# Attention step of a hybrid streaming encoder layer: the transposes of a tile's weights put ahead of an older tile's value sums in TensorE's queue

## The chip, the cores and the metric

The kernel runs on one core of one Trainium2 chip. TensorE does the matrix products and the transposes, VectorE and ScalarE take the results out of its banks (PSUM) and do the elementwise work, GpSimd does a few powers, and SyncE issues the DMAs. Each engine works through its own queue in program order, and they meet at semaphores. The metric is the device time of one execution in microseconds (us).

## The reference

One encoder layer is computed for a prompt of 1024 frames and, with the same weights, for a sample of 32 frames that has 256 cached ones behind it. One input projection gives the inputs of two mixers, and their outputs are merged:

```
h = rmsnorm(x, g_in) @ w_in           # split: dq, dk, dv, dg, gq, gk, gv, gg, ga, mg
# differential attention, per head, with a mask over chunks of 64 frames
p = softmax(q k^T * DK ** -0.5 + mask)           # for both halves of q and k
a = p[:, :, 0] - lam * p[:, :, 1]                # the combined weights
oa = a @ v
# gated linear attention (GLA), a recurrence over the frames
oa = rmsnorm(oa) * (1 - lam_init) * silu(da_gate)
ob = rmsnorm(ob) * silu(gla_gate)
x + (g_a * (oa @ w_branch_a) + g_b * (ob @ w_branch_b)) @ w_out
```

There are four attention heads with 64 columns in each half of q and k and 128 in v, and everything is in float32. The part that matters here is `a` and `a @ v`, per head and per tile of 128 queries.

## The kernel before

The frames are cut into nine tiles: eight of 128 (the prompt) and one of 32 (the sample). `stage_list` writes out by hand one list of stages, in order. Every engine's program walks through that same list and, for each stage, does its own part of it, or nothing where it has none. So the place of a stage in the list sets where its work stands in the queue of each engine that has a part in it, and how the counts of the shared banks run (`pt_before` for the transposes' bank, `po_before`, `n_pofree` and `n_oa` for the sums' bank).

The layer is done in this order: the rows of x are normed and transposed; the projection runs as units (24 matmuls each: 8 blocks of rows by 3 products of high and low halves, for a third of the frames), first for GLA with its recurrence between; then head by head the attention, whose steps have the remaining units of the projection (the next head's gate, the merge gates) as filling; then the merge and the output product.

`step(h, i, units, more)` (from L194) writes one step of the attention of head h. A step works on four tiles at once, so that each tile goes through the kernel over four steps:

- `aS` of tile i: the scores of both halves on TensorE into the score banks (L1460, the mask L1464). VectorE takes the maxima (L1168, L1171) and ScalarE the exponentials (L897).
- `aN` of tile i-3: VectorE norms the output (L1160).
- `aV` of tile i-2, the value sums: TensorE multiplies the transposed weights by v into the one sums' bank `out_bank` (L1492); VectorE takes them out (L1192) and makes a scaled copy (L1195, L1196). TensorE waits for ScalarE's copy of that tile's transposed weights and for the bank to be free.
- `aX` of tile i-1, part 0: TensorE transposes up to four blocks of the combined weights into the one `transpose_bank` (L1477); ScalarE copies them out (L911). TensorE waits for the combined weights (semaphore `weights_combined`) and for the bank to be free.
- the units of the step (heads 0 to 2 have one in each step, head 3 has six in nine steps), with the splits of weights into halves (ScalarE L551, VectorE L555) and the products of the gates (stage `silu`, VectorE L1040).
- `aX` of tile i-1, part 1, for tiles with over four blocks.
- `aO` of tile i-3: TensorE transposes the normed output into the sums' bank (L1500), VectorE multiplies it by the gate (L1212).
- `aC` of tile i: VectorE combines the two softmaxes into the weights (L1179, L1180, and L1183, which ends it and releases `aX` of the next step).
- `aQ` of tile i-2: the sum of squares of its output (ScalarE L918, VectorE L1203 and L1204, GpSimd L962).

TensorE has parts in aS, aV, aX and aO alone; ScalarE in aS, aX and aQ; VectorE in aN, aS, aC, aV, aQ and aO; GpSimd in aQ. After the nine tiles of a head three more steps bring its last tiles to their end: for heads 0 to 2 they stand between the units of the next head's q and k, for head 3 between the splits of the two branches (L880, L1152) that the merge reads.

Of the kernel before, what the change touches and what calls it, by code (L numbers as in the profile page):

```python
# [59 lines left out]
def groups(nt):  # L60

    return [range(b, min(b + 4, nt)) for b in range(0, nt, 4)]


def key_tiles(i):

    if i < TT:
        return [(P * k, P, k) for k in range(i + 1)]
    return [(0, DEC, TT), (DEC, P, TT + 1), (DEC + P, P, TT + 2)]
# [40 lines left out]
def stage_list(tiles):  # L110

    at = {(k, i): t for t, (k, i, _) in enumerate(tiles)}
    stages = []

    later = []

    def whole(kind, i):

        for th in range(3):
            unit(kind, i, th)  # L120

    def flush():
        while later:
            stages.append(later.pop(0))

    def unit(kind, i, th):
        t = at[kind, i]
        if th == 0:
            stages.append(("split", t + 1))
        if later and kind in ("mg", "dg"):  # L130
            stages.append(later.pop(0))
        stages.append(("unit", t, th))
        if later:
            stages.append(later.pop(0))
        if th == 2:
            if kind in ("gg", "dg"):
                stages.append(("silu", t))
            elif kind in ("gv", "dv", "dk"):
                later.extend(("tokens", t, q) for q in range(3))
            elif kind == "dq":  # L140
                stages.append(("cload", i))
            elif kind == "mg":
                stages.append(("mgout", t))

    def fillers(units, steps, late=0.0):

        out, done = [], 0
        weight = [1 + late * n for n in range(steps)]
        for n in range(steps):
            upto = round(len(units) * sum(weight[:n + 1]) / sum(weight))  # L150
            out.append(units[done:upto])
            done = upto
        return out


    for what in X_ORDER:
        if isinstance(what, int):
            stages.append(("x", what))
            if what in (2, 3):
                stages.append(("split", what - 2))  # L160
        else:
            stages.append(("unit",) + what)
    stages.insert(-1, ("split", 2))
    stages.append(("la",))
    mg = 0
    for j in range(2):
        if j:
            whole("gk", j)
        whole("gq", j)
        for e in range(2):  # L170
            whole("gv", 2 * j + e)
        for e in range(2):
            whole("gg", 2 * j + e)
        flush()
        fill = fillers([("mg", mg + e, th) for e in range(MG_GLA) for th in range(3)], NTT)
        mg += MG_GLA

        stages.append(("gE", j, 0))
        for c in range(NTT):
            stages.append(("gL", j, c))  # L180
            if c:
                stages.append(("gN", j, c - 1))
            if c + 1 < NTT:
                stages.append(("gE", j, c + 1))
            for u in fill[c]:
                unit(*u)
            if c:
                stages.append(("gT", j, c - 1))
            stages.append(("gO", j, c))
        stages.append(("gN", j, NTT - 1))  # L190
        stages.append(("gT", j, NTT - 1))
    stages.append(("obout",))

    def step(h, i, units, more=()):  # L194


        def ok(n):
            return 0 <= n < NTT
        gr = len(groups(len(key_tiles(i - 1)))) if ok(i - 1) else 0
        if ok(i):  # L200
            stages.append(("aS", h, i))
        if ok(i - 3):
            stages.append(("aN", h, i - 3))
        if ok(i - 2):
            stages.append(("aV", h, i - 2))
        if ok(i - 1):
            stages.append(("aX", h, i - 1, 0))
        for u in units:
            unit(*u)
        stages.extend(more)  # L210
        if gr == 2:
            stages.append(("aX", h, i - 1, 1))
        if ok(i - 3):
            stages.append(("aO", h, i - 3))
        if ok(i):
            stages.append(("aC", h, i))
        if ok(i - 2):
            stages.append(("aQ", h, i - 2))

    for h in range(H):  # L220
        whole("dq", h)
        if h:
            step(h - 1, NTT, [])
            step(h - 1, NTT + 1, [("dk", h, 0)])
            stages.append(("cache", h))
            step(h - 1, NTT + 2, [("dk", h, 1)])
            unit("dk", h, 2)
        else:
            stages.append(("cache", h))
            whole("dk", h)  # L230
        whole("dv", h)
        units = []
        if h == 0:
            whole("dg", 0)
        if h + 1 < H:
            units += [("dg", h + 1, th) for th in range(3)]
        more = MG_ATT[h]
        units += [("mg", mg + e, th) for e in range(more) for th in range(3)]
        mg += more
        fill = fillers(units, NTT, LATE[h])  # L240
        for i in range(NTT):
            if h == H - 1 and i == NTT - 2:
                stages.append(("bload", 0))
                stages.append(("bload", 1))
            step(h, i, fill[i])
            if i == 1:
                flush()

    stages.append(("bload", 2))
    stages.append(("split", len(tiles) + 1))  # L250
    pieces = [("bsplit", n) for n in range(NBS - 1)]
    pieces[1:1] = [("bload", 3)]
    for i, n in enumerate(TAIL):
        if i == 2:
            stages.append(("merge", 0))
        step(H - 1, NTT + i, [], pieces[:n])
        del pieces[:n]
    stages.append(("bsplit", NBS - 1))
    return stages
# [1306 lines left out]
```

## Time and profile before

| | us |
|---|---|
| timed runs, median of 3 | 1085.87 |
| lowest and highest | 1085.56, 1087.32 |
| the profiled execution | 1081.79 |
| its span, first to last instruction | 1080.0 |

| engine | busy us | share of the span |
|---|---|---|
| TensorE (PE) | 992.2 | 92% |
| VectorE (DVE) | 485.1 | 45% |
| ScalarE (ACT) | 328.7 | 30% |
| GpSimd (POOL) | 50.1 | 5% |

Busy time is what the profiler records for the instructions of an engine; overlapping matmuls count once. The mean granted clock of TensorE over the span is 0.964 of full speed. A row of a timeline gives the start from the span's begin in us, the duration in us, the engine, the line of the kernel, the operation, what it writes and reads, the shape and the number of like instructions in a row; in square brackets stands how long the engine had been idle before it, where that is over 0.15 us, and which instruction ended the wait.

### The profile page before, as it was taken

The numbers are of one execution on the slowest core, as the hardware profiler recorded it, in microseconds if no ns is written. First come the engines' busy times: TensorE is split into PE (matmuls) and PEld (weight loads), VectorE is DVE, ScalarE is ACT, GpSimd is POOL, SyncE is SP. The second block draws the span as 40 slices with busy tenths as digits, with TensorE's granted clock in tenths as the row PEclk, the third lists the DMA queues.
The fourth block names the chain that finished last, engine by engine and source line by source line (L and its number), as shares of the span: only waits on it lengthen the run. The fifth ranks groups of instructions, "written<-read, shape, count | busy, mean of one in ns | idle before, by whom it ended". The sixth has DMA issues, their size and how long they took to land.

```text
span 1080.0 us, 15277 instructions
## 1 busy us (share of the span) xinstructions
PE 992.2 (92%) x6204; PEld 914.9 (85%) x6204; DVE 485.1 (45%) x1107; ACT 328.7 (30%) x775; POOL 50.1 (5%) x77
## 2 busy tenths in 40 slices
PE   2889999999999999999999899999999789979997
PEld 1889988898989888898899789888987679978884
DVE  3630166661026765105731573257236666563222
ACT  4442422221232222124532442335233522222010
POOL 2200000000000000000000000000000000000000
PEclk9999989999998999999999999999999979999999
DMA  6202101112110111520121113111322264423321
GB/s 213 83 21 59 42 1 41 40 40 84 40 42 5 37 40 41 177 80 20 41 69 50 50 41 89 40 41 40 89 61 80 62 196 147 153 67 120 108 78 68
DMA packets 86167, 75.51 MB, mean 70 GB/s; under 512 B 3681, under 2 KB 77810, under 8 KB 85970
## 3 DMA queue, kind: packets, MB, share of 16 engines
q1 hardware_dynamic: 86098, 74.54, 22.3%
q8 instruction: 49, 0.80, 0.3%
q14 instruction: 20, 0.16, 0.0%
HBM read 54.81 MB, written 19.73 MB: 69 GB/s over the span
## 4 chain that ended last, share of the span: by engine, by line
PE 83%; DVE 10%; ACT 3%; issue 2%; DMA 1%; SPq 0%; POOL 0%; POOLq 0%; ACTq 0%; DVEq 0%
PE proj_bank L1279 15%; PE proj_bank L1280 15%; PE proj_bank L1281 15%; PE score_banks L1279 6%; PE score_banks L1280 6%; PE score_banks L1281 6%; PE score_banks L1403 4%; PE out_bank L1492 4%; PE score_banks L1460 3%; DVE gla_scores L1117 2%; PE transpose_bank L1477 1%; DMA x_rows<-in_x_prompt 1%; PE transpose_bank L1365 1%; DVE q_decayed L1074 1%; DVE decays L1077 1%
## 5 line engine op out<-in xcount | busy, mean ns | idle before, releaser
L1279 PE MATMUL proj_bank<-x_hi,w_hi 128*128 128x352 f32 x1080 | 364.6, 338 | 3.8 <-ACT gla_q L802 3.0
L1280 PE MATMUL proj_bank<-x_lo,w_hi 128*128 128x352 f32 x1080 | 353.4, 327 | 0.0
L1281 PE MATMUL proj_bank<-x_hi,w_lo 128*128 128x352 f32 x1080 | 353.3, 327 | 0.0
L1279 PEld LDWEIGHTS proj_bank<-x_hi,w_hi 128*128 128x128 f32 x1080 | 209.6, 194 | 6.0 <-ACT gla_q L802 3.3
L1280 PEld LDWEIGHTS proj_bank<-x_lo,w_hi 128*128 128x128 f32 x1080 | 209.6, 194 | 0.0
L1281 PEld LDWEIGHTS proj_bank<-x_hi,w_lo 128*128 128x128 f32 x1080 | 208.5, 193 | 0.0
L555 DVE TENSOR_TENSOR w_lo<-w_raw,w_hi 128x1024 fp32r<-128x1024 f32 x53 | 64.8, 1223 | 162.1 <-ACT w_hi L551 162.1
L897 ACT ACTIVATE probs<-score_banks,softmax_stats 128x128 f32<-128x128 f32 (+8 forms) x72 | 51.2, 712 | 76.3 <-DVE softmax_stats L1171 72.5
L1168 DVE TENSOR_REDUCE softmax_stats<-score_banks 128x1 f32<-128x128 f32 (+8 forms) x72 | 51.5, 715 | 50.3 <-PE score_banks L1464 50.2
L1279 PE MATMUL score_banks<-branches_hi,w_hi 128*128 128x352 f32 x192 | 64.4, 335 | 2.3 <-DVE branches_lo L1152 2.3
L1279 PE MATMUL score_banks<-w_out_hi,mixed_hi 128*128 128x512 f32 (+2 forms) x160 | 60.4, 377 | 5.6 <-DVE w_out_lo L555 5.6
L1280 PE MATMUL score_banks<-branches_lo,w_hi 128*128 128x352 f32 x192 | 63.1, 328 | 0.0
L1281 PE MATMUL score_banks<-branches_hi,w_lo 128*128 128x352 f32 x192 | 62.8, 327 | 0.0
L1281 PE MATMUL score_banks<-w_out_hi,mixed_lo 128*128 128x512 f32 (+2 forms) x160 | 60.1, 376 | 0.0
L1280 PE MATMUL score_banks<-w_out_lo,mixed_hi 128*128 128x512 f32 (+2 forms) x160 | 60.1, 376 | 0.0
L551 ACT ACTIVATE w_hi<-w_raw 128x1024 fp32r<-128x1024 f32 x53 | 55.7, 1051 | 0.0
L812 ACT ACTIVATE feature_stage<-proj_bank 128x352 f32<-128x352 f32 x48 | 22.3, 464 | 106.0 <-PE proj_bank L1281 106.0
L1492 PE MATMUL out_bank<-da_v,probsT 128*128 128x128 f32 (+2 forms) x312 | 46.3, 294 | 5.2 <-DVE branch_out L1212 4.6
L1403 PE MATMUL score_banks<-q_decayed,decays 64*128 64x64 f32 (+1 forms) x488 | 49.7, 275 | 0.0
L1403 PEld LDWEIGHTS score_banks<-q_decayed,decays 64*128 64x128 f32 (+1 forms) x488 | 49.0, 192 | 0.0
L1492 PEld LDWEIGHTS out_bank<-da_v,probsT 128*128 128x128 f32 (+2 forms) x312 | 38.4, 192 | 11.1 <-ACT probsT L911 5.3
L1265 DVE SCALAR_TENSOR_TENSOR branch_out<-score_banks,branch_out 128x512 f32<-128x512 f32 (+1 forms) x18 | 12.4, 690 | 71.4 <-PE score_banks L1281 69.6
(159 smaller groups left out, 1236.6 us busy)
## 6 DMA issues: line engine op xcount, KB each, us to landing
w_raw<-in_w_in SPq DMA_DIRECT2D x45, 512.0 KB, 4.4
merge_tanh_scratch<-feature_stage SPq DMA_DIRECT2D x16, 528.0 KB, 3.1
feature_stage<-merge_tanh_scratch SPq DMA_DIRECT2D x8, 528.0 KB, 4.4
merge_tanh<-merge_tanh_scratch SPq DMA_DIRECT2D x8, 528.0 KB, 4.1
x_rows<-in_x_prompt SPq DMA_DIRECT2D x8, 512.0 KB, 4.8
branch_out<-in_x_prompt SPq DMA_DIRECT2D x8, 512.0 KB, 3.6
out<-branch_out SPq DMA_DIRECT2D x8, 512.0 KB, 2.6
gla_branch_scratch<-branch_out SPq DMA_DIRECT2D x1, 2112.0 KB, 7.3
```

Source lines behind the costliest of these rows:

```text
L551: nc.scalar.activation(halves(w)[0], raw_slot(w), ACT.Copy).then_inc(s_whi, 1)
L555: nc.vector.tensor_tensor(halves(w)[1], raw_slot(w), halves(w)[0].bitcast(F), ALU.subtract).then_inc(s_wlo, 1)
L812: nc.scalar.activation(FT[ft_no[t] % NFT][:, cols], bank, ACT.Tanh, scale=0.5).then_inc(s_uout, 1)
L897: nc.scalar.activation(pm[0:n, 0:nk], SC[0:n, 2 * m:2 * m + 2, :].rearrange("p b c -> p (b c)")[:, 0:nk], ACT.Exp, bias=sm[0:n, s % 4, 2 + ...
L1117: last = nc.vector.tensor_tensor(out, out, ML[0:n, :, l, 0:n // 2].rearrange("p e (b w) -> p e b w", w=half), ALU.add)
L1168: link(nc.vector.reduce_max(mm[:, m:m + 1], SC[0:n, 2 * m:2 * m + 2, :].rearrange("p b c -> p (b c)")[:, 0:nk], axis=AX.X))
L1279: nc.tensor.matmul(out, wh, xh, start=first, stop=False)
L1280: nc.tensor.matmul(out, wh, xl, start=False, stop=False)
L1281: return nc.tensor.matmul(out, wl, xh, start=False, stop=last)
L1403: last = nc.tensor.matmul(SC[0:n, 2 + e, 64 * l:64 * l + n // 2], g["E"][k % 2][r, l, 0:n], second(g["QE"][k % 2][r, l, :], l, n), start=T ...
L1460: done[m] = nc.tensor.matmul(SC[0:n, 2 * m + b, 0:w], t_["Q"][h % 2][r, tok(i)], t_["K"][h % 2][r, cc], start=True, stop=not masked)
L1492: last = nc.tensor.matmul(PO[0:n, 0:DV], t_["AT"][s % 2][0:w, e, 0:n], t_["V"][h % 2][0:w, vt, :], start=e == 0, stop=e == len(kt) - 1)
```

## The change

In `step` the stage `aX` of tile i-1, part 0, is put ahead of the stage `aV` of tile i-2. Nothing else is changed.

```diff
@@ -201,10 +201,10 @@
             stages.append(("aS", h, i))
         if ok(i - 3):
             stages.append(("aN", h, i - 3))
+        if ok(i - 1):
+            stages.append(("aX", h, i - 1, 0))
         if ok(i - 2):
             stages.append(("aV", h, i - 2))
-        if ok(i - 1):
-            stages.append(("aX", h, i - 1, 0))
         for u in units:
             unit(*u)
         stages.extend(more)
```

## Rows read from the trace of the kernel before

**Rows 1.** The page: busy time by engine, and the chain that ended last by engine.
```profile
PE 992.2 (92%) x6204; PEld 914.9 (85%) x6204; DVE 485.1 (45%) x1107; ACT 328.7 (30%) x775; POOL 50.1 (5%) x77
...
PE 83%; DVE 10%; ACT 3%; issue 2%; DMA 1%; SPq 0%; POOL 0%; POOLq 0%; ACTq 0%; DVEq 0%
```

**Rows 2.** TensorE's waits, 487 to 875 us: total us, times, longest us.
```profile
PE transpose_bank L1477 <- DVE probs L1183: 5.1, 4, 1.4
```

**Rows 3.** Timeline, head 0, steps 3 and 4, TensorE and VectorE.
```profile
504.85 0.71 PE L1492 MATMUL out_bank<-da_v,probsT 128*128 128x128 f32 x4
...
506.26 0.62 DVE L1183 SCALAR_TENSOR_TENSOR probs<-probs,softmax_stats,probs 128x384 f32<-128x384 f32 x1
...
506.93 0.55 PE L1477 MATMUL transpose_bank<-ident,probs 128*128 128x128 f32 x3 [1.37 <-DVE probs L1183]
...
510.88 1.23 DVE L555 TENSOR_TENSOR w_lo<-w_raw,w_hi 128x1024 fp32r<-128x1024 f32 x1 [0.95 <-ACT w_hi L551]
...
512.02 0.34 DVE L1212 SCALAR_TENSOR_TENSOR branch_out<-out_bank,branch_norm_gains,da_gate 128x128 f32<-128x128 f32 x1
...
512.78 0.75 DVE L1183 SCALAR_TENSOR_TENSOR probs<-probs,softmax_stats,probs 128x512 f32<-128x512 f32 x1
512.79 0.94 PE L1492 MATMUL out_bank<-da_v,probsT 128*128 128x128 f32 x6
```

**Rows 4.** Timeline, head 0, step 5.
```profile
518.98 0.89 DVE L1183 SCALAR_TENSOR_TENSOR probs<-probs,softmax_stats,probs 128x640 f32<-128x640 f32 x1
...
519.76 1.16 PE L1492 MATMUL out_bank<-da_v,probsT 128*128 128x128 f32 x8
```

**Rows 5.** Timeline, head 0, steps 7 and 8.
```profile
534.40 1.15 DVE L1183 SCALAR_TENSOR_TENSOR probs<-probs,softmax_stats,probs 128x896 f32<-128x896 f32 x1
...
535.23 1.61 PE L1492 MATMUL out_bank<-da_v,probsT 128*128 128x128 f32 x12
...
541.58 0.35 DVE L1212 SCALAR_TENSOR_TENSOR branch_out<-out_bank,branch_norm_gains,da_gate 128x128 f32<-128x128 f32 x1 [1.89 <-PE out_bank L1500]
...
542.07 1.83 PE L1492 MATMUL out_bank<-da_v,probsT 128*128 128x128 f32 x14
...
542.34 1.28 DVE L1183 SCALAR_TENSOR_TENSOR probs<-probs,softmax_stats,probs 128x1024 f32<-128x1024 f32 x1
```

**Rows 6.** Timeline of TensorE, head 0, step 9, without the units.
```profile
560.07 1.95 PE L1492 MATMUL out_bank<-da_v,probsT 128*128 128x128 f32 x16
561.94 0.32 PE L1477 MATMUL transpose_bank<-ident,probs 32*32 32x32 f32 x3
562.50 0.30 PE L1500 MATMUL out_bank<-ident,da_out_normed 128*128 128x128 f32 x1 [0.23 <-issue]
```

**Rows 7.** Timeline, head 3, steps 8 and 9.
```profile
849.28 1.28 DVE L1183 SCALAR_TENSOR_TENSOR probs<-probs,softmax_stats,probs 128x1024 f32<-128x1024 f32 x1
849.51 2.90 PE L1492 MATMUL out_bank<-da_v,probsT 128*128 128x128 f32 x14
...
857.86 2.05 PE L1492 MATMUL out_bank<-da_v,probsT 128*128 128x128 f32 x16 [0.64 <-ACT probsT L911]
...
858.00 0.51 DVE L1183 SCALAR_TENSOR_TENSOR probs<-probs,softmax_stats,probs 32x288 f32<-32x288 f32 x1
...
861.10 0.30 PE L1500 MATMUL out_bank<-ident,da_out_normed 128*128 128x128 f32 x1 [0.93 <-DVE da_out_normed L1160]
```

**Rows 8.** Timeline of TensorE, single waits in heads 1, 2 and 3.
```profile
597.61 0.27 PE L1365 MATMUL transpose_bank<-ident,feature_stage 128*32 128x128 f32 x1 [1.46 <-ACT probsT L911]
...
701.21 0.27 PE L1365 MATMUL transpose_bank<-ident,feature_stage 128*32 128x128 f32 x1 [1.46 <-ACT probsT L911]
...
824.13 0.30 PE L1500 MATMUL out_bank<-ident,da_out_normed 128*128 128x128 f32 x1 [1.72 <-DVE da_out_normed L1160]
```

**Rows 9.** Projection's instructions by stretch: us, PE, weight loads, ACT, clock, DMA.
```profile
597.90:601.10 3.20, 3.20 (x22) 3.20 (x22) 0.00 (x0) 1.00 0.58 166
701.70:704.90 3.20, 3.20 (x13) 3.20 (x12) 0.00 (x0) 0.50 0.65 173
```

## The prediction, made before the changed kernel was run

> **What bounds the kernel now.** I read the page first. TensorE is busy for 92% of the span, and the chain of waits that ended last runs over it for 83% and over VectorE for 10% [rows 1]. So a microsecond that TensorE idles is a microsecond of the result, unless a later wait of TensorE swallows it; VectorE and ScalarE only matter where they release TensorE. The list of TensorE's waits over the attention stretch comes second: the moved instructions, L1477, waited for the combined weights of L1183 four times, 5.1 us in all [rows 2]. The other 32 tiles' first transposes did not wait for them, and the question is why. The timeline answers it.
>
> I call step i of a head the call step(h, i). TensorE does there: scores of tile i (aS), value sums of tile i-2 (aV, L1492), first transposes of tile i-1 (aX, L1477), one projection unit of some 4 us, second transposes, and the transpose of the output of tile i-3 (aO, L1500). The weights of tile i-1 that aX needs are made by VectorE (aC, ending with L1183) at the end of step i-1, behind its work on that step's aO (L1212). So they come up to two microseconds after TensorE has moved on to the scores of step i. The value sums stand in that hole: they need only tile i-2, whose transposed weights ScalarE had long written. In step 8 of head 0 the sums run from 542.07 and the weights are done at 542.34 + 1.28 = 543.62 [rows 5]; the sums of 14 matmuls fill just that time, and TensorE doesn't idle.
>
> **What the change moves.** No instruction is added or removed. On ScalarE, VectorE, GpSimd and SyncE nothing moves either: a program on ScalarE has no case for aV, one on VectorE none for aX, GpSimd looks at neither and SyncE issues no DMA for them. The counts of the transposes' bank and of the sums' bank are kept apart, so all wait values stay as they are. Only TensorE's queue changes: the one to four transposes stand ahead of the sums, and their wait for the weights now has the sums, the unit and all that follows queued behind it.
>
> The cost of a step is how long the weights come after the time at which TensorE has issued its scores, which is where the sums start today. Where it waited before, the transposes started 0.05 us after the end of L1183 (506.26 + 0.62 = 506.88, then 506.93) [rows 3], and I add that.
>
> - Step 2: the weights are ready before the scores; nothing.
> - Step 3: weights at 506.88, sums from 504.85, and TensorE already waited 1.37 us behind the sums. VectorE was held there by the product of the next head's gate (stage silu), which hangs on the unit before and not on this step. The transposes stay at 506.93, idle time becomes 2.08 us, and the sums (506.93 - 1.37 - 504.85 = 0.71 us) go behind: +0.71.
> - Step 4: weights at 512.78 + 0.75 = 513.53, sums from 512.79: 0.79 late. TensorE comes here 0.71 us later than before, and VectorE doesn't: it was in the split L555 until 512.11 and began L1212 with no idle time [rows 3]. So the bounds are 0.08 (VectorE stays) and 0.79 (it moves along); I take 0.2, near the first, since L1212 was held by L555 and not by TensorE.
> - Step 5: 518.98 + 0.89 + 0.05 against 519.76: 0.15. VectorE comes to it from aO, as in step 8 below, so it moves with TensorE and the lateness stays [rows 4]. Step 6 has the same shape and a little less; 0.1.
> - Step 7: 534.40 + 1.15 + 0.05 against 535.23: 0.37 [rows 5], of which I keep 0.3.
> - Step 8: 542.34 + 1.28 + 0.05 against 542.07: 1.60. The scores of the short tile (32 rows) give no cover, L1183 is at its longest, and VectorE had idled 1.89 us until aO released it [rows 5]. It will do so again: +1.60.
> - Step 9 (the next head's start): the weights are long there. Sums run from 560.07 for 1.95 us, then the small transposes (0.32 us), then aO, which waits 0.23 us for VectorE to empty the sums' bank [rows 6]. Those transposes are the cover of that wait; ahead of the sums they leave it open. A gain is out, since aO comes behind both anyway; bounds 0 and 0.32, of which I take 0.2.
>
> A head: 0.71 + 0.2 + 0.15 + 0.1 + 0.3 + 1.6 + 0.2 = 3.26. Heads 0 to 2 have the same work in each step, and in the timeline their rows repeat those of head 0 at the same distances: three times, 9.8 us.
>
> Head 3 has units in only six of its nine steps, and waits that swallow. Step 4's few tenths vanish in the 1.72 us that the next instruction waits anyway [rows 8]. Step 8: 849.28 + 1.28 + 0.05 - 849.51 = 1.10 us; but its 14 matmuls took 2.90 us there [rows 7] against 1.83 for the same 14 in head 0 [rows 5], as the first of them ran at half clock, and later they may run at full clock. Between 0 and 1.1 I take 0.5. Step 9: weights at 858.51 + 0.05, sums from 857.86, 0.7 late, and what follows waited 0.93 us for VectorE [rows 7]; VectorE has its own work in that time, so between 0 and 0.7 I take 0.3. With 0.1 for step 6, head 3 costs 0.9.
>
> Stalls in all: 9.8 + 0.9 = 10.7 us.
>
> **The clock.** The same wait of 1.46 us stands in head 1 (597.61) and head 2 (701.21) [rows 8]. After the first the granted clock stayed at 1.00, the 2.4 GHz level; after the second the next stretch had 0.50, and 13 projection matmuls stand in 3.20 us instead of 22 [rows 9]: 9/22 of 3.20 us, 1.3 us lost. So idle time of this size costs the clock about every second time, and 0.50 came in one of two cases that differ in nothing but their place. (The Trainium skill, TensorE: Matmul & The Clock Gate, Part 1, says that the clock is throttled by default and released by activity; by that rule new idle time costs clock too, and the second row agrees.) Six new idles are longer than that: three of 2.08 us (step 3) and three of 1.60 us (step 8). Between none and six stretches come of them, 0 to 7.8 us; I take every second one, three: 3.9 us.
>
> **The sum.** 10.7 + 3.9 = 14.6 us on the profiled execution, 1081.79 us, would be 1096.4. The timed runs lie 4 us above it, with a median of 1085.87; there the same sum gives 1100.5 us, which I forecast: 1.3% slower.
>
> **Rivals.**
> 1. *Stalls without the clock.* If the new idles all behave like 597.61, only the 10.7 us are left: 1096.6. Chance 0.20.
> 2. *Clock at all six places, and in head 3.* 10.7 + 7.8 to 10 us: 1104.4 to 1106. Chance 0.10.
> 3. *Absorption.* Each stall moves TensorE later, and where VectorE is bound by its own queue the next weights are less late, as I assume for step 4. If that held for step 8 too, its 4.8 us would go, and the clock's loss with it: 9 to 10 us less, about 1091. The 1.89 us for which VectorE idled until TensorE's aO released it speak against it [rows 5]. Chance 0.04.
> 4. *The swap is not felt.* TensorE would run the sums past the waiting transposes: 1086. Against it stands 506.93: the unit's 24 matmuls behind the waiting transposes needed nothing, and the engine sat idle for 1.37 us [rows 3]. (The Trainium skill, same page, "Step-by-step: what each phase is for", says only weight loads are pulled ahead, and that matmuls "themselves stay in program order"; the trace agrees, and by that rule this case is out.) Chance 0.03.
> 5. *Faster.* Transposes that end earlier let ScalarE copy them out earlier, and so free the transposes' bank and feed the next sums earlier. Its place is head 3, where little lies between: the sums at 857.86 waited 0.64 us for such a copy, aO 0.93 us more [rows 7]. If those waits, the 1.72 us of 824.13 [rows 8] and the four of rows 2 all went, 0.64 + 0.93 + 1.72 + 5.1 = 8.4 us: 1077.5. It decides only if the weights stand ready when the scores end, in step 8 1.6 us earlier than rows 5 shows; and ScalarE's copy comes behind its two exponentials of tile i, which start from the same VectorE queue, so an earlier transpose doesn't start it. Chance 0.03.
>
> **How the numbers follow.** The forecast has 0.60. Slower by over 0.2% (2.2 us, about what a measurement of this kernel can tell from no change) are the forecast and rivals 1 to 3: 0.94; within it rival 4, 0.03; faster rival 5, 0.03. The range reaches up to rival 2, 1106. Down it takes in rival 1 with the lower bounds of step 4 (3 x 0.12), step 9 (3 x 0.2) and head 3's last steps (0.8), together 1.8, and some absorption in step 8 (rival 3, up to 1.8 of its 4.8): 1093. Outside stay rivals 3 to 5 and some odds at the edges, less than 2 in 10.
>
> **What the profile after must show.** The list of TensorE's waits: L1477 on L1183 some 14 to 18 times instead of 4, 14 to 16 us instead of 5.1, the longest 2.1 us (step 3), with 1.6 us in step 8; L1492 right behind L1477 without a wait of its own in steps 3 to 8. The same busy time of VectorE and ScalarE. Steps 5 and 6 nearly free. aO in step 9 waiting 0.4 to 0.5 us instead of 0.23. Some two to four new stretches at half clock between 500 and 760 us. I am wrong if L1477's waits are there and the span isn't longer (they were swallowed), if they are missing (the weights come earlier than the timeline says), or if the span grows much more than the waits and the clock explain.

## The result, and the profile after

| | before, us | after, us |
|---|---|---|
| timed, median | 1086.05 (4 runs, 1085.56 to 1087.32) | 1099.71 (4 runs, 1097.30 to 1102.08) |
| the profiled execution | 1081.79 | 1102.08 |
| its span | 1080.0 | 1100.3 |
| mean granted clock | 0.964 | 0.954 |

The ratio is 1.0141, with a 95% interval of 1.0114 to 1.0168: 13.7 us or 1.4% slower. The forecast was 1100.5 us.

The page after has the same counts of instructions and the same busy time on VectorE, ScalarE and GpSimd as before [rows 1]:

```profile
PE 1003.3 (91%) x6204; PEld 924.8 (84%) x6204; DVE 485.1 (44%) x1107; ACT 328.7 (30%) x775; POOL 50.1 (5%) x77
```

TensorE's waits between 487 and 900 us of the changed kernel (total us, times, longest us) answer to [rows 2]:

```profile
PE transpose_bank L1477 <- DVE probs L1183: 16.0, 17, 2.0
...
PE out_bank L1492 <- DVE branch_out L1212: 4.5, 4, 2.9
...
PE out_bank L1500 <- issue: 2.4, 5, 0.5
```

The moved transposes wait 16.0 us for the combined weights instead of 5.1, 17 times instead of 4. The timeline shows where. Head 0, steps 3 and 4, TensorE and VectorE, to be laid beside [rows 3]:

```profile
509.52 0.62 DVE L1183 SCALAR_TENSOR_TENSOR probs<-probs,softmax_stats,probs 128x384 f32<-128x384 f32 x1
510.19 0.55 PE L1477 MATMUL transpose_bank<-ident,probs 128*128 128x128 f32 x3 [2.02 <-DVE probs L1183]
510.58 1.02 PE L1492 MATMUL out_bank<-da_v,probsT 128*128 128x128 f32 x4
...
516.74 0.35 DVE L1212 SCALAR_TENSOR_TENSOR branch_out<-out_bank,branch_norm_gains,da_gate 128x128 f32<-128x128 f32 x1 [1.38 <-PE out_bank L1500]
...
517.51 0.75 DVE L1183 SCALAR_TENSOR_TENSOR probs<-probs,softmax_stats,probs 128x512 f32<-128x512 f32 x1
518.32 0.66 PE L1477 MATMUL transpose_bank<-ident,probs 128*128 128x128 f32 x4 [0.16 <-DVE probs L1183]
518.81 0.83 PE L1492 MATMUL out_bank<-da_v,probsT 128*128 128x128 f32 x6
```

In step 3 the idle time grew from 1.37 to 2.02 us, since the sums that stood ahead of the wait now stand behind it. In step 4 only 0.16 us is left of a lateness of 0.79. L1212 started there behind an idle time of 1.38 us, released by TensorE's aO, where before it came without idle time behind the split L555 [rows 3]. Step 8 of head 0, beside [rows 5]:

```profile
547.36 0.35 DVE L1212 SCALAR_TENSOR_TENSOR branch_out<-out_bank,branch_norm_gains,da_gate 128x128 f32<-128x128 f32 x1 [2.21 <-PE out_bank L1500]
...
548.12 1.28 DVE L1183 SCALAR_TENSOR_TENSOR probs<-probs,softmax_stats,probs 128x1024 f32<-128x1024 f32 x1
549.47 0.66 PE L1477 MATMUL transpose_bank<-ident,probs 128*128 128x128 f32 x4 [1.54 <-DVE probs L1183]
549.96 1.73 PE L1492 MATMUL out_bank<-da_v,probsT 128*128 128x128 f32 x14
```

The 14 matmuls that filled this time before come after it, and TensorE idles 1.54 us. VectorE still idles until aO releases it, 2.21 us here. Step 9 of head 0 on TensorE, beside [rows 6]:

```profile
567.52 0.33 PE L1477 MATMUL transpose_bank<-ident,probs 32*32 32x32 f32 x3
567.77 2.05 PE L1492 MATMUL out_bank<-da_v,probsT 128*128 128x128 f32 x16
570.32 0.30 PE L1500 MATMUL out_bank<-ident,da_out_normed 128*128 128x128 f32 x1 [0.49 <-issue]
```

The transposes no longer cover the emptying of the sums' bank: aO waits 0.49 us instead of 0.23. The clock shows in three stretches of the changed kernel (stretch, us, busy us and count of PE, weight loads, VectorE, ScalarE, GpSimd, then granted clock and DMA), before and after the transposes of step 3, and after those of step 8:

```profile
507.20:510.60 3.40, 1.38 (x12) 0.79 (x9) 2.65 (x7) 0.90 (x4) 0.13 (x1) 1.00 0.00 0
510.60:514.00 3.40, 3.40 (x15) 3.40 (x14) 2.36 (x8) 2.71 (x6) 0.42 (x1) 0.50 0.00 0
549.60:553.00 3.40, 3.40 (x28) 3.40 (x29) 2.15 (x9) 1.54 (x5) 0.55 (x1) 1.00 0.01 2
```

After the 2.02 us the clock was at half for a stretch; after the 1.54 us it wasn't. In heads 1 and 2 the same happened: three stretches after three idles of step 3, none after step 8.

The best ledger is the length of a step, from the first score matmul (L1460) of one to that of the next. In head 0 step 3 went from 7.72 us (503.62 to 511.35) to 9.75 (506.88 to 516.63). All steps of heads 0 to 2 (after minus before, us):

| step | head 0 | head 1 | head 2 |
|---|---|---|---|
| 0 to 2, but for the row below | -0.03 | 0.00 | -0.05 |
| 1, clock alone (the wait of 1.46 us of rows 8) | | +1.54 | +0.02 |
| 3 | +2.03 | +2.07 | +1.91 |
| 4 | +0.12 | +0.13 | +0.13 |
| 5 and 6 | +0.09 | +0.05 | +0.14 |
| 7 | +0.28 | +0.30 | +0.29 |
| 8, to the next head's first scores (with step 9) | +2.00 | +1.95 | +2.11 |

A profile is one execution, and its half-clock stretches differ from one execution to the next: the first scores of head 0 stand at 490.81 us instead of 487.52, though the change touches nothing up to there, and that first part has 51.2 us at half clock instead of 41.0. This is part of why the two profiles differ by 20.3 us and the medians by 13.7.

### The profile page after: what moved, and what is told of

Same layout as the page of the kernel before. It is cut to its first block, busy times and chain, and to the rows that moved or that the text cites. A ratio compares the mean times of both kernels' runs of the same rounds, so it can differ in the third digit from the quotient of the medians.

```text
span 1100.3 us, 15277 instructions
## 1 busy us (share of the span) xinstructions
PE 1003.3 (91%) x6204; PEld 924.8 (84%) x6204; DVE 485.1 (44%) x1107; ACT 328.7 (30%) x775; POOL 50.1 (5%) x77
## 4 chain that ended last, share of the span: by engine, by line
PE 78%; DVE 14%; ACT 4%; issue 3%; DMA 1%; SPq 0%; POOL 0%; POOLq 0%; ACTq 0%; DVEq 0%
PE proj_bank L1279 15%; PE proj_bank L1281 14%; PE proj_bank L1280 14%; PE score_banks L1279 6%; PE score_banks L1280 6%; PE score_banks L1281 6%; PE score_banks L1403 4%; PE out_bank L1492 3%; DVE probs L1183 2%; PE transpose_bank L1477 2%; DVE gla_scores L1117 2%; PE transpose_bank L1365 1%; DMA x_rows<-in_x_prompt 1%; DVE q_decayed L1074 1%; DVE decays L1077 1%
## 5 line engine op out<-in xcount | busy, mean ns | idle before, releaser
L1279 PEld LDWEIGHTS proj_bank<-x_hi,w_hi 128*128 128x128 f32 x1080 | 212.5, 197 | 5.1 <-ACT gla_q L802 2.3
L1280 PEld LDWEIGHTS proj_bank<-x_lo,w_hi 128*128 128x128 f32 x1080 | 212.0, 196 | 0.0
L1281 PEld LDWEIGHTS proj_bank<-x_hi,w_lo 128*128 128x128 f32 x1080 | 210.8, 195 | 0.0
L555 DVE TENSOR_TENSOR w_lo<-w_raw,w_hi 128x1024 fp32r<-128x1024 f32 x53 | 64.8, 1222 | 161.7 <-ACT w_hi L551 161.7
L897 ACT ACTIVATE probs<-score_banks,softmax_stats 128x128 f32<-128x128 f32 (+8 forms) x72 | 51.3, 713 | 74.5 <-DVE softmax_stats L1171 74.3
L1477 PE MATMUL transpose_bank<-ident,probs 128*128 128x128 f32 (+1 forms) x156 | 27.9, 290 | 19.8 <-DVE probs L1183 16.0
```

The source lines that it names most:

```text
L555: nc.vector.tensor_tensor(halves(w)[1], raw_slot(w), halves(w)[0].bitcast(F), ALU.subtract).then_inc(s_wlo, 1)
L897: nc.scalar.activation(pm[0:n, 0:nk], SC[0:n, 2 * m:2 * m + 2, :].rearrange("p b c -> p (b c)")[:, 0:nk], ACT.Exp, bias=sm[0:n, s % 4, 2 + ...
L1279: nc.tensor.matmul(out, wh, xh, start=first, stop=False)
L1280: nc.tensor.matmul(out, wh, xl, start=False, stop=False)
L1281: return nc.tensor.matmul(out, wl, xh, start=False, stop=last)
L1477: last = nc.tensor.transpose(psum3(PT, 4, P)[0:w, e - gr[0], 0:n], t_["P0"][s % 2][0:n, c0:c0 + w], ident[0:n, 0:n])
```

## Experiments

All kernels keep the whole computation. They are made from two switches in `step`: `swap` puts aX ahead of aV, and `early` puts VectorE's stage aC (the combined weights) right behind aV instead of at the end of the step. Only VectorE has a part in aC. The kernel before has both off, the changed one has `swap` on:

```diff
+        if swap and ok(i - 1):
+            stages.append(("aX", h, i - 1, 0))
         if ok(i - 2):
             stages.append(("aV", h, i - 2))
-        if ok(i - 1):
+        if not swap and ok(i - 1):
             stages.append(("aX", h, i - 1, 0))
+        if early and ok(i):
+            stages.append(("aC", h, i))
         for u in units:
             unit(*u)
...
-        if ok(i):
+        if not early and ok(i):
             stages.append(("aC", h, i))
```

In their traces the lines stand six further on: L1483 is the transposes, L1498 the sums, L1506 aO, L1189 the weights, L1218 VectorE's part of aO. Each timed run has its span and its mean granted clock, and from them the time at half clock: 2 x (1 - clock) x span. A stretch of 3.4 us at half clock costs some 1.55 us: step 1 of head 1 took 1.54 us longer with one, and step 3 of head 0 took 9.75 us with one (after) and 8.17 without (in e2 below). At that rate a microsecond of half-clock time is worth 0.45 us, and so it is reckoned below. This is an upper value: over the repeated runs of before, the time rose by 0.32 to 0.38 us with each.

| kernel | median us | before beside it | ratio, 95% interval | half-clock us, mean |
|---|---|---|---|---|
| e1_swap8 | 1091.86 | 1085.38 | 1.0061 (1.0040 to 1.0081) | 86.1 |
| e2_swap3 | 1087.71 | 1085.38 | 1.0028 (1.0006 to 1.0049) | 87.6 |
| e3_swap_rest | 1086.59 | 1085.38 | 1.0013 (0.9995 to 1.0031) | 76.8 |
| after_again | 1100.96 | 1085.38 | 1.0151 (1.0119 to 1.0183) | 98.6 |
| e4_swap_early | 1072.42 | 1083.94 | 0.9879 (0.9862 to 0.9897) | 68.0 |
| e5_early | 1076.11 | 1083.94 | 0.9906 (0.9886 to 0.9925) | 74.3 |
| e6_swap_early2 | 1090.96 | 1083.94 | 1.0050 (1.0028 to 1.0071) | 81.1 |
| e7_swap_early7 | 1086.36 | 1083.94 | 1.0021 (1.0001 to 1.0041) | 77.8 |
| e4_again | 1074.72 | 1083.84 | 0.9921 (0.9893 to 0.9949) | 73.6 |
| e8_early_not9 | 1074.42 | 1083.84 | 0.9916 (0.9889 to 0.9942) | 76.2 |
| e9_late2 | 1084.65 | 1083.84 | 1.0005 (0.9982 to 1.0028) | 86.1 |
| e10_late7 | 1083.46 | 1083.84 | 0.9993 (0.9975 to 1.0011) | 80.0 |

The runs of before had 86.9, 85.2 and 84.3 us at half clock in the three groups. Each mean of the last column is good to 1 to 3 us (standard error), as single runs of one kernel scatter by 3 to 8. Kernels of different groups are best compared by their distance from the runs of before beside them.

### Parts of the change

```diff
-        swap = True
+        swap = i == 8
```

> Only step 8 of each head has the transposes ahead of the sums; all other steps stand as before. Theory (the cost is how late the combined weights come in a step, 1.54 us in step 8 of heads 0 to 2 after the change, and 0.5 to 1.2 us in head 3): 3 x 1.54 + 0.5 to 1.2 = 5.1 to 5.8 us on the 1086.0 of before, 1091.1 to 1091.8, and no new stretch at half clock, since the changed kernel has none there. Rival B (the order itself costs, the same in every one of the 33 steps that it touches, by sums that VectorE takes out later: 13.7 / 33 = 0.41 us a step): 4 x 0.41, 1087.7.

Measured: 6.5 us slower than before, with no more half-clock time. TensorE's waits in its trace:

```profile
PE transpose_bank L1483 <- DVE probs L1189: 11.3, 8, 1.5
```

That is 6.2 us more than before, four waits of 1.54 us, head 3's among them. The theory holds, but its price for head 3 was too low (0.5 to 1.2). Rival B's 1.7 us lies under the interval, which begins at 4.3 us.

```diff
-        swap = True
+        swap = i == 3 and h < 3
```

> Only step 3 of heads 0 to 2 is swapped. Theory: TensorE's idle time there goes from 1.37 to 2.0 us, the 0.71 us of sums fall behind it three times (2.1 us), and each of the three idles brings a stretch at half clock of 1.3 us (3.9 us): 1092.0. Rival A (the clock has no part in the cost): 2.1 us alone, 1088.1. Rival B (0.41 us a step): 1087.2.

Measured: 2.3 us slower. The waits are the expected ones (2.0 us three times), but in this trace one of the three idles was followed by a half-clock stretch, and over its 12 runs there is no more half-clock time than before. The theory's 6 us lies above the interval (0.6 to 5.3 us), and rival A's 2.1 inside it; but rival B's 1.2 is inside it too, so time alone doesn't choose between these two. Where the clock didn't fall, step 3 was 0.45 us longer.

```diff
-        swap = True
+        swap = i not in (3, 8)
```

> All steps but 3 and 8 are swapped. Theory: step 4 is now late by its full 0.79 us, as nothing delays TensorE in step 3 (in the changed kernel it was 0.16), steps 5 to 7 cost 0.09, 0.01 and 0.27, step 9 some 0.25: 1.4 us a head, three times, and 0.4 in head 3, 4.6 us: 1090.6, with waits of 0.79 us in step 4. Rival C (step 4 costs 0.16 whatever stands in step 3, so no absorption): 2.7 us, 1088.7. Rival B (0.41 us a step, 26 steps): 1096.7.

The trace shows rival C wrong: step 4 is late by nearly its full lateness once step 3 stands as before. Step 4 of head 0:

```profile
512.93 0.34 DVE L1218 SCALAR_TENSOR_TENSOR branch_out<-out_bank,branch_norm_gains,da_gate 128x128 f32<-128x128 f32 x1
513.69 0.75 DVE L1189 SCALAR_TENSOR_TENSOR probs<-probs,softmax_stats,probs 128x512 f32<-128x512 f32 x1
514.50 0.66 PE L1483 MATMUL transpose_bank<-ident,probs 128*128 128x128 f32 x4 [0.72 <-DVE probs L1189]
515.00 0.83 PE L1498 MATMUL out_bank<-da_v,probsT 128*128 128x128 f32 x6
```

With step 3 left as before, step 4 waits 0.72 us and is 0.69 us longer; in the changed kernel these were 0.16 and 0.12. The steps of heads 0 to 2 are 4.6 us longer together, which is the expected sum without head 3. The time rose by 1.2 us only (-0.5 to +3.4), so the forecast of 1090.6 missed, and rival B's 1096.7 is out. The runs had 10 us less at half clock (worth 4.5 us), which makes up the difference; the expectation had no term for that.

> The changed kernel as it is, as the measure of the three beside it. 1099.7 us, as before. Theory: the parts (step 8 alone, step 3 alone, the rest) add up to it less the absorption in step 4 (3 x 0.63 us = 1.9): 5.5 + 6.0 + 4.6 - 1.9 = 14.2 us, 1100.2.

Measured: 15.6 us over before by the medians, 15.9 by the means (1100.70 and 1084.78). It has 11.7 us more half-clock time, worth 5.3 us, which leaves 10.6 us of stalls. The medians of the three parts rise by 6.5 + 2.3 + 1.2 = 10.0 us in place of the expected sum. The stalls add up: in the steps of heads 0 to 2 without half-clock stretches the parts have 4.7 (e1), 1.35 (e2) and 4.6 us (e3), less 1.7 for step 4 that makes 8.9, and the changed kernel has 8.9. The clock does not add up: the parts have next to none of the whole's extra half-clock time.

In head 1 of this trace no half-clock stretch followed the idle of step 3, so that TensorE came to step 4 only 0.45 us later than before. There VectorE was still held by the split and went into L1212 without idle time:

```profile
624.13 0.34 DVE L1212 SCALAR_TENSOR_TENSOR branch_out<-out_bank,branch_norm_gains,da_gate 128x128 f32<-128x128 f32 x1
624.89 0.75 DVE L1183 SCALAR_TENSOR_TENSOR probs<-probs,softmax_stats,probs 128x512 f32<-128x512 f32 x1
625.70 0.66 PE L1477 MATMUL transpose_bank<-ident,probs 128*128 128x128 f32 x4 [0.27 <-DVE probs L1183]
```

The wait is the 0.72 of e3 less these 0.45 us. Where a stretch did follow, as in all three heads of the first profile, TensorE came 2 us later, VectorE had run out of work and waited for aO, and 0.16 us of the wait stayed.

### The cause taken away

```diff
-        early = False
+        early = True
```

> The changed order, and VectorE combines the weights of tile i (stage aC) right behind its part of aV instead of at the end of the step, so that they are ready some 4 us before TensorE asks for them. Theory (only the late weights cost): the 16 us of waits of L1477 on L1183 go, the 1.4 us of step 9 in three heads stay, no idle is left in steps 3 and 8: 5.1 - 1.4 = 3.7 us under before's 1085.4 in this company, some 1081.7, and 18 us or more under the changed kernel. Rival B (the order itself costs, by sums that VectorE takes out later): the 1.4 + 4.5 us or more stay beside late sums, 1088 or more.

> Before's order (sums ahead of transposes), with VectorE's stage aC early as in the run beside it. Theory: before's own four waits of L1477 on L1183 (5.1 us) go: 1080.3, and the swapped order beside it is 1.4 us slower, by step 9 alone. Rival B: the swapped one is 4 us or more slower than this. If VectorE's queue is the limit (the weights early, something else late), a wait of the same size stands elsewhere and the time stays at 1085.

(e5 has `swap = False` beside it.) With the weights early, the changed order is no longer slower: 1072.4 us, 11.5 us under before, and e5 is 3.7 us behind it. Of these 3.7 us, 2.9 go with its 6.3 us more half-clock time. e4 measured again (below) has the ratio 0.9921, so the two measurements of e4 stand on either side of e5's 0.9906, and by time the two orders can't be told apart. L1483 no longer waits for L1189 in either trace. Step 4 of head 0 in e4, and then in e5:

```profile
506.90 0.75 DVE L1189 SCALAR_TENSOR_TENSOR probs<-probs,softmax_stats,probs 128x512 f32<-128x512 f32 x1
...
508.71 0.34 DVE L1218 SCALAR_TENSOR_TENSOR branch_out<-out_bank,branch_norm_gains,da_gate 128x128 f32<-128x128 f32 x1
508.76 0.66 PE L1483 MATMUL transpose_bank<-ident,probs 128*128 128x128 f32 x4
509.25 0.85 PE L1498 MATMUL out_bank<-da_v,probsT 128*128 128x128 f32 x6
```

```profile
513.07 0.75 DVE L1189 SCALAR_TENSOR_TENSOR probs<-probs,softmax_stats,probs 128x512 f32<-128x512 f32 x1
...
514.87 0.35 DVE L1218 SCALAR_TENSOR_TENSOR branch_out<-out_bank,branch_norm_gains,da_gate 128x128 f32<-128x128 f32 x1
515.36 0.91 PE L1498 MATMUL out_bank<-da_v,probsT 128*128 128x128 f32 x6 [0.33 <-DVE branch_out L1218]
```

The weights are done over a microsecond before the scores are. Now VectorE's part of aO is what comes last, and with the sums first they wait 0.33 us for their bank (the list of e5 has nine waits of L1498 for L1218, 6.2 us, against four of 4.5 us in e4). The transposes, which don't need that bank, fill that hole. By the lengths of its steps, head 0 of e4 gains 0.6 us on e5 in steps 3 to 7, most of it in this way in step 4, and loses 0.45 from step 8 to the next head's first scores, where step 9 stands. So the order that loses 15 us with late weights loses nothing with early ones, and rival B is out: e5 would have to be 4 us or more ahead. The theory, which had e5 ahead by 1.4 us, had no term for the waits on L1218. Both were faster than expected; half-clock time fell too (to 68 and 74 us from 85, worth 7.8 and 5.0 us).

```diff
-        early = False
+        early = i == 2
```

> The changed order, with stage aC early in step 2 of each head alone, which takes the 2.0 us idle out of step 3 and leaves all others. Theory with the clock: 3 x 2.0 us of idle go, step 4's wait rises from 0.16 to 0.72 as in the run that left step 3 unswapped (+1.7), and three stretches at half clock go (4.6 us): 1100.3 - 6.0 + 1.7 - 4.6 = 1091.4, with a half-clock time of some 10 us less than the changed kernel's 97 us. Rival A (the clock's extra time doesn't come from step 3): 1096.0 and no less half-clock time.

Measured: 1090.96 us, 0.4 us from the theory, with 16 to 17 us less half-clock time than the changed kernel. By the distance from before it is 7.0 us in place of the changed kernel's 15.6. That the sum fits is in part luck, as its parts differ: less came back from the idles, and more from the clock (some 7.5 us instead of 4.6). In the trace, step 3 is 1.63 us shorter than before, and step 4's wait is not 0.72 but 1.32 us:

```profile
510.13 0.34 DVE L1218 SCALAR_TENSOR_TENSOR branch_out<-out_bank,branch_norm_gains,da_gate 128x128 f32<-128x128 f32 x1
510.88 0.75 DVE L1189 SCALAR_TENSOR_TENSOR probs<-probs,softmax_stats,probs 128x512 f32<-128x512 f32 x1
511.69 0.66 PE L1483 MATMUL transpose_bank<-ident,probs 128*128 128x128 f32 x4 [1.32 <-DVE probs L1189]
```

VectorE goes into L1218 without idle time, so it stays where it was while TensorE comes earlier. It is the absorption of step 4 from the other side: most of what step 3 gave back, step 4 took.

```diff
-        early = False
+        early = i == 7
```

> The changed order, with stage aC early in step 7 of each head alone, which takes the 1.54 us idle out of step 8. Theory: 4 x 1.5 = 6.0 us off the changed kernel's 1100.3, 1094.3; the waits of 2.0 us in step 3 stay, and the half-clock time stays. Rival (absorption: a wait of the same size comes back in the step behind, since VectorE's work is only moved): under 2 us off, 1098.5 or more.

Measured: 1086.36 us, 14 us under the changed kernel instead of 6 (13 by the distance from before). The four waits of 1.54 us are gone, and those of 2.01 us in step 3 stand:

```profile
PE transpose_bank L1483 <- DVE probs L1189: 10.2, 13, 2.0
```

No wait came back behind them: no absorption. The rest of the gain is half-clock time, 77.8 us against some 97.

### One idle at a time

e9 and e10 have aC early in every step but one, so that in heads 0 to 2 nothing but the one idle differs from e4, which was run again beside them. e8 asks for the price of step 9.

> The changed order with stage aC early in every step, once more, as the measure of the three beside it. 1072.4 us, 11 to 13 us under before; half-clock time some 68 us.

Measured: 1074.72 us, 9.1 us under before; half-clock time 73.6 us.

```diff
-        early = True
+        early = i != 2
```

> As the run with stage aC early in every step, but late in step 2 of each head, so that the 2.0 us idle of step 3 comes back alone. Theory: step 3 was 2.1 us longer with it at full clock (+0.45 against -1.64 by the steps' lengths), three times, 6.3 us, and two of three such idles bring a stretch at half clock of 1.55 us: 3.1 us; 1072.4 + 9.4 = 1081.8, with 7 us more half-clock time. Rival A (no clock lost by this idle): 1078.7 and the same half-clock time.

Measured: 9.9 us over e4_again, with 12.5 us more half-clock time (the theory: 9.4 us, and 7). Its trace has the 2.02 us again, and half clock behind each of the three, here the one of head 0:

```profile
510.79 0.55 PE L1483 MATMUL transpose_bank<-ident,probs 128*128 128x128 f32 x3 [2.02 <-DVE probs L1189]
```
```profile
508.60:512.00 3.40, 1.38 (x15) 1.25 (x13) 3.26 (x9) 0.20 (x2) 0.55 (x1) 1.00 0.00 0
512.00:515.40 3.40, 3.40 (x14) 3.40 (x13) 3.13 (x10) 2.70 (x6) 0.00 (x0) 0.51 0.00 0
```

```diff
-        early = True
+        early = i != 7
```

> As the run with stage aC early in every step, but late in step 7 of each head, so that the 1.54 us idle of step 8 comes back alone. Theory (this idle costs its own length and no clock, as no stretch at half clock followed it in the changed kernel's trace): 3 x 1.54 + 1.2 = 5.8 us, 1078.2, the same half-clock time. Rival (it costs clock too, as the run that removed it had 19 us less half-clock time): 1081 or more, with 7 us or more of half-clock time on top.

Measured: 8.7 us over e4_again, at the rival's price (1081 or more, 8.6 over 1072.4), with 6.4 us more half-clock time than e4_again. That is the theory's 5.8 us of stalls and 2.9 us of clock. The 6.4 us are not far outside the scatter, and in heads 0 to 2 the trace doesn't show them: after the three idles of 1.54 us in heads 0 to 2 the clock stayed at 1.00, as here:

```profile
542.97 0.66 PE L1483 MATMUL transpose_bank<-ident,probs 128*128 128x128 f32 x4 [1.54 <-DVE probs L1189]
```
```profile
546.40:549.80 3.40, 3.40 (x25) 3.38 (x24) 0.72 (x3) 0.67 (x2) 0.00 (x0) 1.00 0.00 0
```

In head 3 it does show a part. There the idle of step 8 begins 1.2 us after the end of another of 2.7 us, and the clock stayed at half for 6.8 us; in e4_again, without the idle of step 8, for 3.4 us. First e10, then e4_again:

```profile
845.66 0.52 PE L1483 MATMUL transpose_bank<-ident,probs 128*128 128x128 f32 x3 [2.71 <-ACT probsT L917]
...
848.43 1.12 PE L1483 MATMUL transpose_bank<-ident,probs 128*128 128x128 f32 x4 [1.54 <-DVE probs L1189]
```
```profile
847.40:850.80 3.40, 2.37 (x11) 2.37 (x12) 2.48 (x8) 1.52 (x5) 0.55 (x1) 0.50 0.02 5
850.80:854.20 3.40, 3.40 (x16) 3.40 (x15) 1.48 (x6) 0.01 (x1) 0.00 (x0) 0.50 0.00 0
```
```profile
842.90:846.30 3.40, 3.40 (x17) 2.66 (x14) 2.25 (x9) 2.17 (x8) 0.55 (x1) 0.50 0.02 5
846.30:849.70 3.40, 3.40 (x25) 3.40 (x25) 1.63 (x6) 0.00 (x0) 0.00 (x0) 1.00 0.00 0
```

All five traces with that idle in head 3 (after, after_again, e1, e6, e10) have 6.8 us there; of the nine others one has (e8), seven have 3.4 and one none.

```diff
-        swap = True
+        swap = not (i == NTT and h < 3)
```

> As the run with stage aC early in every step, but in step 9 of heads 0 to 2 the sums stand ahead of the transposes again. Theory: the small transposes cover the wait of aO for the sums' bank there, which goes back from 0.49 to 0.24 us, and the step is 0.45 us shorter, three times: 1.4 us under the run beside it. Rival (the step's length is set by the next head's units, so nothing is gained): the same time.

(on top of e4.) aO in step 9 waits 0.24 us again, and the three lengths from step 8 to the next head's first scores, which contain step 9, are 0.5 to 0.6 us shorter than in e4_again. By time the two can't be told apart (1074.42 and 1074.72), as 1.4 us is less than the spread of half-clock time among these runs.

## Why the prediction was right

**The mechanism** was as told: the sums had filled the time in which the weights were still being made, and the transposes that wait for these weights now hold them up. e4 and e5 show that the late weights are the cause: with them early, the waits of L1477 and the loss against the old order are both gone. Rival 4 (not felt) and rival 5 (faster) fell with the 17 waits of L1477; rival 3 (absorption in step 8) with e1 and e7, which put in and took out the 1.54 us without any of it coming back. Rival 1 (1096.6) lies under the interval of the result, which begins at 1098.4. Rival 2 (1104.4 or more) is at its upper end; the traces speak against it, as none shows a fallen clock behind the idle of step 8 in heads 0 to 2. (Two sums of the rivals were off: rival 2's upper end is 1106.6, and rival 3's two terms, 4.8 and 3.9, make 8.7 and not 9 to 10. Neither touches the forecast.)

**The steps.** Step 8's 1.60 came as 1.54 us of idle time, the 0.3 of step 7 as 0.29, the 0.15 and 0.1 of steps 5 and 6 as 0.05 to 0.14 together. Step 4's choice between 0.08 and 0.79 was near, with 0.12 in the first profile. Its reason (VectorE is held by the split while TensorE comes later) holds where the clock didn't fall in step 3: with step 3 left alone the cost is 0.69 (e3), with TensorE 0.45 us later it is 0.24 (head 1 of after_again). The 0.12 itself had another reason: behind a half-clock stretch TensorE came 2 us later and VectorE waited for aO, as the 1.38 us before L1212 show. Two terms were mis-sized. Step 3: 0.71 was the length of the sums' row, but the last matmul of a row overlaps with what follows (after the change the transposes of step 3 run from 510.19 to 510.74, and the sums begin at 510.58). Moving four matmuls, some 0.11 us apart by the rows of 4 and of 14 (0.71 and 1.83 us), costs 0.45, as the heads whose clock didn't fall show. Step 9: 0.2 was 0.45 (in e3, where step 8 is as before), above its upper bound of 0.32. aO came 2.43 us after the first instruction of the pair before (560.07 to 562.50) and 2.80 after (567.52 to 570.32); of these 0.37 us, 0.26 are its longer wait for the bank, and what the rest of the 0.45 is stays open. That the two errors cancel is luck; with steps 4 to 8 a little cheaper, a head cost 2.96 us instead of 3.26. Head 3 cost more than its 0.9: its step 6 waited 0.31 us instead of 0.1, and its step 8 idled 1.22 us (1.54 in e1 and after_again), above its upper bound of 1.1, with 6.8 us at half clock where I had hoped for the sums to run at full clock.

**The clock.** Three stretches were forecast from "every second" of six idles; in the profile three of six came, but not spread as the forecast had it: all behind the 2.02 us, none behind the 1.54, and each cost 1.55 us instead of 1.3. So the rule was a guess from two cases, and that the number fits is luck. Over all traces the 2.0 us idle of step 3 was followed by half clock 11 times of 15, the 1.54 of heads 0 to 2 never in 15, the 1.37 that before had in step 3 never in 9, and the 1.46 of [rows 8] 12 times of 28. The whole change costs 11.7 us more half-clock time (5.3 us) beside 10.6 us of stalls in its second set of runs; forecast were 3.9 and 10.7. With the lower price of 0.32 to 0.38 us it would be some 4 beside 12.

**What stays open.** Which idle costs how much clock. For the idle of step 3 the traces speak: heads 0 to 2 had 17.1 and 13.7 us at half clock in the changed kernel and 13.7 in e9, against 0 to 6.8 in the eleven others. But e2 and e7, which have this idle too, are among these eleven: it brought one stretch in e2 and two in e7, and why not three is not shown. e7 and e10 put 19 and 6 us on the idle of step 8, behind which no trace shows a fallen clock in heads 0 to 2, and the 3.4 us of head 3 are too few for the 19. e3 has 10 us less than before with more idle time. A part of such differences has nothing to do with the change: up to the first scores, where all these kernels are the same, the 14 traces had between 41.0 and 58.0 us at half clock. So the clock's share of the loss, some 4 to 5 us, is shown as a sum and not by its causes, and the sum over parts does not hold for it.

## What to carry to other kernels

Where an engine works through its queue in order, ask of each instruction that waits which operand comes last and what could run in that time. Work that needs nothing new belongs ahead of the wait; here the sums of an older tile were that work, and moving them behind the wait cost 1.4%. The better repair is at the other end: the weights were late because their maker did other work first, and with aC moved ahead of it on VectorE, the same changed order ran in 0.9879 and 0.9921 of before's time, level with the old order and the same repair (0.9906). An order is only right or wrong for given arrival times.

## What the runs showed of the hardware that was not expected

Idle times of TensorE that differ little have very different prices. Right behind 1.37 and 1.54 us no half-clock stretch came in heads 0 to 2, in 24 cases; behind the 1.46 us of [rows 8], at another place, one came in 12 of 28, behind 2.0 us in 11 of 15, and around the 2.7 us that head 3 waits for ScalarE's copy in 13 of 14. So the length of an idle alone does not tell, and a stretch of 3.4 us costs 1.55 us more. One and the same kernel differs by several microseconds: before ran between 1073.74 and 1089.58 us over these groups, with 57.9 us at half clock in its fastest run and 97.9 in its slowest.
